# Expert blocks of a routed feed-forward layer: one fixed block in place of two, another order of the blocks, and a rank table stored in two parts

**Trace summary.** One profiled execution on the slowest core, in us unless ns is written; L12 is line 12 of the kernel. 1 busy time (PEld: TensorE's weight loads), 2 busy tenths in 40 slices (PEclk: granted clock), 3 DMA queues, 4 the chain that ended last, 5 costly groups with the idle time before them and its releaser, 6 DMA issues. The chain is left out here.

```text
span 1632.4 us, 33356 instructions
## 1 busy us (share of the span) xinstructions
PE 1474.2 (90%) x14502; PEld 765.4 (47%) x14502; DVE 481.6 (30%) x759; ACT 287.6 (18%) x336; POOL 295.5 (18%) x363
## 2 busy tenths in 40 slices
PE   1898898998897999999999999998988989899786
PEld 1787786887674343343433433442332333334232
DVE  5436678463576111110211110211111011011103
ACT  2436442544341000000000000000000000000001
POOL 0302211664200011111111111121111111110110
PEclk7799999999996999999999999999999999999987
DMA  8331112556828799999999999999999999999966
GB/s 336 103 104 52 53 52 78 211 176 232 276 108 312 282 397 404 400 349 407 390 408 409 407 395 408 401 403 406 405 399 407 400 408 392 409 409 410 410 266 261
DMA packets 106827, 511.57 MB, mean 313 GB/s; under 512 B 12321, under 2 KB 12525, under 8 KB 68699
## 3 DMA queue, kind: packets, MB, share of 16 engines
q1 hardware_dynamic: 97858, 488.93, 76.2%
q0 software_dynamic: 7616, 17.33, 3.2%
q10 hardware_dynamic: 1210, 3.22, 0.5%
HBM read 499.61 MB, written 15.60 MB: 316 GB/s over the span
## 5 line engine op out<-in xcount | busy, mean ns | idle before, releaser
L1927 PE MATMUL ps<-raw_a,hsT 128*32 128x512 f32 x4192 | 467.4, 596 | 28.6 <-DMA raw_a<-in_w 28.6
L1927 PEld LDWEIGHTS ps<-raw_a,hsT 128*32 128x32 f32 x4192 | 125.3, 110 | 354.7 <-issue 275.8
L1951 PE MATMUL ps<-raw_a,aT 128*32 128x256 f32 x4224 | 237.4, 381 | 9.9 <-DMA raw_a<-in_w 9.8
L1566 DVE TENSOR_SCALAR glu<-ps 128x768 f32<-128x768 f32 (+3 forms) x33 | 28.4, 861 | 637.7 <-PE ps L1927 637.7
L1951 PEld LDWEIGHTS ps<-raw_a,aT 128*32 128x32 f32 x4224 | 127.4, 110 | 110.6 <-DMA raw_a<-in_w 18.6
L1927 PE MATMUL ps<-raw_b,hsT 128*32 128x512 f32 x1376 | 151.7, 593 | 4.5 <-DMA raw_b<-in_w 4.4
L1182 ACT ACTIVATE sig<-glu 128x768 f32<-128x768 f32 (+3 forms) x33 | 25.3, 766 | 684.5 <-DVE glu L1566 684.5
L920 POOL DMA_INDIRECT expert_rows<-y_out,cur_row x87 | 86.8, 998 | 314.6 <-DVE y_out L1588 263.7
L1634 PE MATMUL ps<-uT_hi,w_hi 128*128 128x512 f32 x288 | 118.1, 410 | 6.2 <-PEq L380 6.2
L1636 PE MATMUL ps<-uT_hi,w_lo 128*128 128x512 f32 x288 | 114.5, 398 | 0.0
L1635 PE MATMUL ps<-uT_lo,w_hi 128*128 128x512 f32 x288 | 114.5, 397 | 0.0
(11 more groups left out here) (309 smaller groups left out, 1480.7 us busy)
## 6 DMA issues: line engine op xcount, KB each, us to landing
raw_a<-in_w SPq DMA_DIRECT2D x304, 1024.0 KB, 21.4
raw_b<-in_w SPq DMA_DIRECT2D x92, 1024.0 KB, 21.9
stage<-in_w_in SPq DMA_DIRECT2D x22, 1024.0 KB, 5.4
stage<-in_w_ada SPq DMA_DIRECT2D x16, 1024.0 KB, 4.8
ada_in<-in_w_ada SPq DMA_DIRECT2D x8, 1024.0 KB, 18.9
y_in<-expert_rows SPq DMA_DIRECT2D x8, 1024.0 KB, 11.9
stage<-in_w_mix_out SPq DMA_DIRECT2D x4, 1024.0 KB, 5.0
x_in<-in_x SPq DMA_DIRECT2D x4, 512.0 KB, 6.4
```

The lines of the kernel that those rows point to most:

```text
L1566: dve.tensor_scalar(glu[:, 0:g, :], ps[:, 0:g, 0:256], LIMIT, None, ALU.min).then_inc(glu_ready, 1)
L1927: mm = pe.matmul(ps[Q * j:Q * (j + 1), q, :].rearrange("p (h n) -> p h n", h=2), hsT[:, (k * g + q) * Q:(k * g + q + 1) * Q], w[:, :, 256 ...
L1951: mm = pe.matmul(y_place(b, q, j), aT[:, c * g + q, Q * k:Q * (k + 1)], raw_slot(slot)[:, c * D + 256 * j:c * D + 256 * (j + 1)], start=False,
```

**Old kernel.**

| what | value |
| --- | --- |
| time, median of 3 runs | 1640.45 us (1637.28 to 1641.51) |
| the profiled execution's own time | 1634.16 us |
| span of the profile | 1632.4 us |
| PE (TensorE matmul) busy | 1474.2 us, 90% |
| DVE (VectorE) busy | 481.6 us, 30% |
| POOL (GpSimd) busy | 295.5 us, 18% |
| bytes moved by DMA | 511.57 MB |
| weight chunks loaded into raw_a and raw_b | 304 + 92 of 1024 KB each |

**Task.**

```python
D_MODEL, SEQ, N_EXPERTS, TOP_K, D_FF = 1024, 512, 32, 4, 1024

def reference(...):
    u = rms_norm(h, norm_mix_w) * (1.0 + scale_m) + shift_m
    proj = u @ w_in
    y_a = hgrn2_mixer(...) @ w_hgrn_out
    y_b = short_conv_mixer(...) @ w_conv_out
    merged = sigmoid(ga) * y_a + sigmoid(gb) * y_b
    h = h + gate_m * (merged @ w_mix_out)
    u = rms_norm(h, norm_ffn_w) * (1.0 + scale_f) + shift_f
    h = h + gate_f * moe_ffn(u, w_router, b_router, w1, b1, w2, b2)
    return rms_norm(h, norm_final_w)

def moe_ffn(u, ...):                      # 512 tokens, 4 of 32 experts each
    logits = u @ w_router + b_router
    top_vals, top_idx = lax.top_k(logits, TOP_K)
    probs = softmax(top_vals)
    for each expert e, for its tokens:    # w1[e] 1024x2048, w2[e] 1024x1024, all float32
        hid = hs @ w1[e] + b1[e]
        glu, lin = split(hid)
        glu = minimum(glu, 7.0); lin = clip(lin, -7.0, 7.0)
        act = glu * sigmoid(1.702 * glu) * (lin + 1.0)
        y = act @ w2[e] + b2[e]           # weighted by probs, summed over a token's four experts
```

**Change tried.** Only expert 0 keeps a fixed block (three groups). The order becomes 3, then five blocks of two groups, 5, 2, 3, 2, 2, 4, and then two, three, three in turn, closed by a two. TensorE does block 0's w2 chunks directly after its w1 chunks. Of the ring's first 16 chunks, 12 are now expert 0's, and the other four belong to a ranked expert. The ranks part of the table `bt` is stored before the list of extra blocks is made. The tables' row spread moves into block 0 (after its fourth chunk), and `slot_row` is made on POOL instead of DVE.

```diff
-FIXED = 2
+FIXED = 1
 def plan():
-    threes, twos = list(range(4, 18)), list(range(18, 31))
-    order = [(0, 3), (1, 3), (twos[0], 2), (twos[1], 2), (2, 5), (threes[0], 3), (twos[2], 2), (3, 4)]
...
+    threes, twos = list(range(3, 16)), list(range(16, 31))
+    order = [(0, 3)] + [(r, 2) for r in twos[:5]] + [(1, 5), (twos[5], 2), (threes[0], 3), (twos[6], 2), (twos[7], 2),
+                                                     (2, 4)]
+    threes, twos = threes[1:], twos[8:]
+    while threes:
+        order += [(twos.pop(0), 2), (threes.pop(0), 3), (threes.pop(0), 3)]
+    order.append((twos.pop(0), 2))
...
-        chunks = [(0, "w1", j) for j in range(8)]
-        for b in range(1, NSTATIC):
+        chunks = [(0, "w1", j) for j in range(8)] + [(0, "w2", j) for j in range(4)] + [(1, "w1", j) for j in range(8)]
+        for b in range(2, NSTATIC):
             chunks += [(b, "w1", j) for j in range(8)] + [(b - 1, "w2", j) for j in range(4)]
...
             def _(sp):
-                for n in (8, 9, 12):
-                    load_chunk(sp, n, 1)
+                for n in (8, 9):
+                    load_chunk(sp, n, 0)
...
                 sp.wait_ge(u2_ready, TT)
-                for n in (10, 13, 14, 15):
-                    load_chunk(sp, n, 1)
+                load_chunk(sp, 10, 0)
                 sp.wait_ge(slot_used, 4 * TT)
                 sp.wait_ge(counted, TT + 1)
-                load_chunk(sp, 11, 1)
-                for n in range(RAWS, RAWS + 4):
-                    load_chunk(sp, n, 0)
-                n = extra_count(sp)
-                for c in range(RAWS + 4, C0):
+                load_chunk(sp, 11, 0)
+                sp.wait_ge(bt_ready, 1)
+                for c in range(12, C0):
...
             def _(pool):
+                def slot_rows(t):
+                    pool.wait_ge(columns_ready, t + 1)
+                    for j in range(TOP * t, TOP * (t + 1)):
+                        pool.tensor_scalar(slot_row[:, j, :], iota, pos[:, j:j + 1], None,
+                                           ALU.is_equal).then_inc(slot_row_ready, 1)
...
             def _(dve):
-                dve.wait_ge(spread_done, 1)
-                chain(dve.tensor_scalar(row4[:].rearrange("p g n -> p (g n)"), ps[:, 3, :], 4.0,
-                                        const[:, C_PART + 2:C_PART + 3], ALU.mult, ALU.add))
...
                 dve.wait_ge(over_sum, 1)
+                by_rank = ps[0:1, 5, 192:192 + E]
+                dve.tensor_copy(btf[:, 0:E], by_rank)
...
+                dve.tensor_copy(bt[:, 0:B_LIST], btf[:, 0:B_LIST]).then_inc(bt_ready, 1)
...
+                dve.tensor_copy(bt[:, B_LIST:B_END], btf[:, B_LIST:B_END]).then_inc(bt_ready, 1)
+
+                dve.wait_ge(spread_done, 1)
+                (row4 and tok2 as before, from here on)
...
             def _(pe):
-                first_block = {1: extras, 5: shares, 7: spread_shares}
+                first_block = {1: extras, 3: spread_rows, 5: shares, 7: spread_shares}
...
                 ranks()
                 turn_rows(0, landed(0))
-                pe.wait_ge(spread_read, 1)
                 for b in range(NSTATIC):
...
-                    if b >= 1:
...
+                    if b >= 2:
+                        second(b - 1)
                     turn_act(b)
+                    if b == 0:
+                        pe.wait_ge(bt_ready, 3)
+                        second(0)
```

More of the change, by code:

```diff
@@ L92, in shape_constants @@
     c[:, C_PART + 2] = p // Q
-    c[:, C_PART + 3] = -p + 65536.0 * (p < 2) * (2 - p)
+    c[:, C_PART + 3] = -p + 65536.0 * (p < 1)
     c[:, C_RESET:C_RESET + TOKENS] = (np.arange(TOKENS) % P != 0)[None, :]
@@ L728, in extra_count @@
         def extra_count(eng):
-            eng.wait_ge(bt_ready, 1)
+            eng.wait_ge(bt_ready, 2)
             return 1 + eng.value_load(bt[0:1, B_NEX:B_NEX + 1], min_val=0, max_val=MAX_EXTRA - 1)
@@ L797, in _ @@
                 sp.dma_start(wfin[:], norm_final_w.rearrange("(a n) -> a n", a=1).to_broadcast([P, D])).then_inc(wfin_in, 16)
+                n = extra_count(sp)
                 with sp.Fori(0, n) as x:
@@ L860, in _ @@
                 pool.wait_ge(mix_done, TT)
+                slot_rows(0)
+                pool.wait_ge(slot_row_ready, TOP)
                 pool.memset(hs[:].rearrange("p a n -> p (a n)"), 0.0).then_inc(hs_zero, 1)
@@ L922, in scatter @@
                                             oob_is_err=False).then_inc(scattered[s], 16)
+                for t in range(1, TT):
+                    slot_rows(t)
                 for s in range(2):
@@ L930, in _ @@
                 select(0, 0)
[L931 to L934, removed]
+                pool.wait_ge(bt_ready, 1)
+                for b in (1, 2, 3):
                     gather(b)
                     select(b, expert_of(pool, b))
-                pool.wait_ge(bt_ready, 2)
+                n = extra_count(pool)
+                pool.wait_ge(bt_ready, 3)
                 for i in range(LAST):
@@ L1452, in columns @@
                             dve.wait_ge(slot_used, used + j - TOP + 1)
[L1453 to L1459, removed]
                         dve.tensor_scalar(slot_col[:, j % TOP, :], iota, qcol[:, j:j + 1], vv[:, a, j:j + 1],
@@ L1478, in _ @@
                 top(0)
+                put(0)
                 join(3)
@@ L1481, in _ @@
                 normed(3)
-                put(0)
                 put(1)
@@ L1494, in _ @@
                 dve.tensor_scalar(tab[:, 0, :], ps[:, 5, 0:P], UNFILLED, None, ALU.add).then_inc(tab_ready, 1)
-                dve.wait_ge(spread_done, 1)
-                chain(dve.tensor_scalar(row4[:].rearrange("p g n -> p (g n)"), ps[:, 3, :], 4.0,
-                                        const[:, C_PART + 2:C_PART + 3], ALU.mult, ALU.add))
-                chain(dve.tensor_copy(tok2[:], ps[0:2 * Q, 1, 0:2 * P]))
-                dve.tensor_scalar(tok2[:], tok2[:], 2, None, ALU.logical_shift_right).then_inc(spread_read, 1)
                 dve.wait_ge(counted, TT + 1)
@@ L1508, in _ @@
                                                ALU.subtract))
-                chain(dve.tensor_scalar(key[:, 0:1], key[:, 0:1], 131072.0, None, ALU.add))
-                chain(dve.tensor_scalar(key[:, 1:2], key[:, 1:2], 65536.0, None, ALU.add))
+                chain(dve.tensor_scalar(key[:, 0:1], key[:, 0:1], 65536.0, None, ALU.add))
                 chain(dve.tensor_scalar(perm[:], key[:], cnt[:, 1:2], None, ALU.is_gt))
@@ L1518, in _ @@
                 dve.wait_ge(over_sum, 1)
+                by_rank = ps[0:1, 5, 192:192 + E]
+                dve.tensor_copy(btf[:, 0:E], by_rank)
+                dve.tensor_scalar(btf[:, B_COL:B_COL + E], by_rank, 4.0, None, ALU.mult)
+                chain(dve.tensor_scalar(btf[:, B_NEXT:B_NEXT + E], by_rank, 4.0, 1.0, ALU.mult, ALU.add))
+                dve.tensor_copy(bt[:, 0:B_LIST], btf[:, 0:B_LIST]).then_inc(bt_ready, 1)
                 chain(dve.tensor_copy(cnt[:, 4:5], ps[0:E, 5, 0:1]))
@@ L1533, in _ @@
                 dve.wait_ge(list_sum, 1)
-                by_rank = ps[0:1, 5, 192:192 + E]
                 last_rank = sequence[LAST][0]
-                dve.tensor_copy(btf[:, 0:E], by_rank)
-                dve.tensor_scalar(btf[:, B_COL:B_COL + E], by_rank, 4.0, None, ALU.mult)
-                dve.tensor_scalar(btf[:, B_NEXT:B_NEXT + E], by_rank, 4.0, 1.0, ALU.mult, ALU.add)
                 for k, r in ((0, last_rank), (1, E - 1)):
@@ L1545, in _ @@
                 chain(dve.tensor_copy(btf[:, B_NEX:B_NEX + 1], ps[0:1, 5, 32:33]))
-                dve.tensor_copy(bt[:], btf[:]).then_inc(bt_ready, 1)
+                dve.tensor_copy(bt[:, B_LIST:B_END], btf[:, B_LIST:B_END]).then_inc(bt_ready, 1)
+                dve.wait_ge(spread_done, 1)
+                chain(dve.tensor_scalar(row4[:].rearrange("p g n -> p (g n)"), ps[:, 3, :], 4.0,
+                                        const[:, C_PART + 2:C_PART + 3], ALU.mult, ALU.add))
+                chain(dve.tensor_copy(tok2[:], ps[0:2 * Q, 4, 256:512]))
+                dve.tensor_scalar(tok2[:], tok2[:], 2, None, ALU.logical_shift_right).then_inc(spread_read, 1)
                 dve.wait_ge(pexp, 1)
@@ L1595, in _ @@
                     swish(b)
-                    if b >= 1:
+                    if b == 0:
+                        weigh_out(0, 0, place[0, "w2", 3] + 1)
+                    if b >= 2:
                         if b >= 3:
@@ L1815, in _ @@
                 logits(2)
-                slots(0)
                 count(1)
                 turn(3)
-                slots(1)
+                slots(0)
                 count(2)
                 logits(3)
+                slots(1)
                 slots(2)
@@ L1838, in spread, with spread_rows @@
                     return mm
[L1840 to L1845, removed]
+                def spread_rows():
+                    pe.wait_ge(tab_ready, 2)
+                    spread(0)
+                    for h in range(2):
```

(13 more changed lines are left out.)

**Effect.** New time over old: 0.9778, so faster.

| | before | after |
| --- | --- | --- |
| time, median | 1639.38 us (1637.28 to 1641.51, 4 runs) | 1603.09 us (1602.33 to 1603.49, 4 runs) |
| the profiled execution's own time | 1634.16 us | 1602.83 us |
| span of the profile | 1632.4 us | 1601.1 us |
| weight chunks loaded | 304 + 92 = 396 | 292 + 92 = 384 |
| bytes moved by DMA | 511.57 MB | 498.69 MB |

The ratio is 0.9778, with a 95% interval of 0.9761 to 0.9795: faster, by 36.3 us. The forecast of 1634.5 us, and its range from 1627 us up, missed it.

A forecast was written before the change was run, and what follows sets the result against it. The prediction held that weight transfers bound the kernel from about 560 us on. Savings of 3 + 2 + 1 = 6 us led to 1634.5 us, with a range of 1627 to 1667 us.

The forecast's parts named there:

- the likeliest case: Whole kernel: the number of extra blocks stays as before, giving 6 us less and 1634.5 us.
- 3 + 2 + 1 = 6 us less: Whole kernel: 3 us at the five-group block, 2 us from block 0's earlier rows, 1 us from a shorter bias step.
- the reverse: Extra blocks: an overflowing expert 1 now gets a large enough block, giving about 1603 us.
- The warning that 12 more chunks could come: Extra blocks: one more expert can overflow its ranked block, adding 12 chunks at 2.6 us, giving 1665 us.
- Transfers bound the kernel, groups are free: From about 560 us on, weight transfers set the time, at 2.6 us a chunk; fewer groups alone buy nothing.
- The stop at the largest block: At the five-group block the DMA share is 0.87 over 20 us; five two-group blocks ahead should save 3 us.
- The earlier start: Block 0: first rows land 3 to 4 us earlier, the row spread takes back 1 to 2 us.
- The last term, a shorter bias step: At the start: a w2 bias of 0.51 us in place of a w1 bias of 1.47 us, saving 1 us.

**Why the prediction was wrong.**

**The main cause, which the forecast priced and then set aside.** The change wins 36 us (1639.4 to 1603.1 us), and about 30 of them because one whole expert block is no longer computed. Expert 1 has 106 tokens by the reference's router. As a fixed block it had three groups, 96 rows, and the last ten rows took an extra turn of the loop with all twelve chunks of its weights. Ranked, it comes second and gets 128 rows. The kernel before with only its second fixed expert exchanged (expert 2, 82 tokens, in place of expert 1) took 1608.6 against 1638.2 us; the kernel after with one empty extra block forced took 1633.0 against 1603.1 us. So a turn is worth 29.5 to 30 us, of 36. The profiles show it in the counts: 396 weight chunks before, 384 after. In the timelines a turn takes 32 us; why the times give 2 us less was not found.

**The step that failed** is the assumption of the likeliest case that the number of extra blocks stays, so that the forecast was 3 + 2 + 1 = 6 us less and had no term for a turn. Measured was one extra block fewer, 29.5 to 30 us. The prediction called an overflowing expert 1 that now gets a large enough block "the reverse", gave it about 1603 us, and left it outside the range. It said rightly that the profile shows no expert counts; but the profile did show that exactly one extra block ran (396 chunks are 33 experts' worth), and the counts are not a matter of chance: they follow from the reference and its inputs. Counting the tokens of each expert and holding them against both plans gives one extra block before and none after. Even without the counts, the expert that is bound to a block whatever its load was the first candidate for the one overflow, and the diff takes just that binding away. The warning that 12 more chunks could come, 1665 us, was priced well (the forced block cost 29.9 us, against 12 x 2.6 = 31 us) and pointed the wrong way. That the forecast leaned towards faster (a chance of 0.47) was luck for most of the gain: all of the change but the turn is worth about 5 us. That this lies near its sum of 6 us is in part chance too, since the terms came out differently (below).

**Transfers bound the kernel, groups are free: right.** In the kernel after the windows of 640 to 760 us and of 1200 to 1400 us have a DMA share of 1.02 at 403 and 402 GB/s. The Trainium skill, "Perfetto Trace Analysis", section "Roofline", puts the ceiling of a single core's 16 DMA engines at about 435 GB/s; the windows of 200 us here stay below it, at 401 to 406 GB/s. Two groups added in the middle of the kernel after left it at 1601.3 us, not above its 1603.1 us, and raised TensorE's busy time between 1000 and 1200 us from 186.9 to 197.8 us.

**The stop at the largest block, which the forecast put at 3 us: right in mechanism, a little small.** Over 640 to 760 us the DMA share rose from 0.98 to 1.02, (1.02 - 0.98) x 120 = 4.8 us. With the old order put back into the kernel after, 5.2 us were lost there again. But that run took 15.35 us more in all, since the old order also puts a three-group block ahead of a new wait of TensorE at about 590 us, which grew from 7.20 to 10.24 us, and 9.2 us of transfers are lost between 595 and 610 us. The forecast saw only what the order does at the largest block; the short second block also lets the queued loads outlast the wait that the change itself brings. That wait comes from VectorE, which now weighs block 0's output ahead of block 1's clamp and waits for weights that POOL copies late; with the copy moved ahead TensorE waited 2.30 us, and the time (1601.8 against 1603.1 us, ranges overlapping) showed no gain.

**The earlier start, which the forecast put at 2 + 1 us: the rows came earlier as estimated, and most of it was spent again.** Counted from the first weight load behind the mixer, block 0's w1 chunks began after 39.8 us in the kernel before (521.37 - 481.55) and after 39.9 us in that kernel with the other fixed expert. In the kernel after it was 37.7 us (521.55 - 483.82), and in five more traces of kernels with the new start, a repeat of the kernel after among them, 36.1 to 36.6 us. So 2 to 4 us were won, where the forecast had 3 to 4. At the ninth chunk it was 73.9 and 74.0 us with the old start, and 74.1 us in the kernel after and 72.0 to 72.2 us in the five others: 2 us were left at best. The row spread inside block 0 took 1.06 + 0.65 us of it. The four w2 chunks that now follow then took 12.0 to 12.5 us, where four w1 chunks had taken 10.8 and 11.1 us at this place. The last term, a shorter bias step, was 0.83 us in place of 1.47 us, not 0.51. The DMA share between 560 and 565 us was 0.22 in the kernel after and 0.60 in its repeat, where the kernel before had 0.91. No run shows the 3 us as a gain in time.

**What stays open.** The kernel after with an extra block forced lies 5.2 us below the kernel before (3 to 7 by the interval). The 4.8 us at the largest block account for it in size, but no run has the new order alone on top of the kernel before. How the start's small gains and losses divide, and what the ranks stored earlier and `slot_row` on POOL do by themselves, was not tried alone.

**What to carry to other kernels.**

Where the amount of work depends on the data, find out first how much of it there is before and after, by running the routing on the inputs; one count decided more here than every wait in the trace. Work bound to a place whatever its load is the first suspect for an overflow, and an overflow of ten rows costs a whole block. In a kernel that the weights' stream bounds, judge an order of blocks by whether the ring has room when an engine has to stop: a wait of 7.2 us behind a two-group block cost about 1 us of transfers, and one of 10.2 us behind a three-group block cost 9 us.

**What the runs showed of the hardware that was not expected.**

TensorE's granted clock fell at a short wait at the start. It was 0.50 (1.2 GHz) between 555 and 560 us in the kernel after, behind a window in which PE was busy for only 1.62 of 5 us. The windows of the kernel after:

```profile
550.00:555.00 5.00, 1.62 (x44) 1.00 0.94 369
555.00:560.00 5.00, 4.34 (x38) 0.50 0.16 46
560.00:565.00 5.00, 5.00 (x80) 0.81 0.22 46
565.00:570.00 5.00, 5.00 (x100) 1.00 1.02 400
```

The same 192 matmuls of four w2 chunks took 12.46 us there and 10.53 us at full clock in the kernel before (from 577.46 us), so the lower clock behind a wait of 3.90 us cost another 1.9 us. In five more traces of kernels with this start, with a wait of 3.75 to 3.92 us at this place, they took 12.0 to 12.2 us. The kernel before has a wait of 3.75 us here too, and the four w1 chunks behind it took 10.82 us against 10.47 us for the next four, so an equal wait cost 0.35 us there. The Trainium skill, "TensorE: Matmul & The Clock Gate", section "What's actually happening", says that the throttled clock is the default state and that activity releases it. The trace agrees: 0.50, 0.81 and 1.00 follow one another while PE is busy again.
